# Clamped decays of a chunked scan as ScalarE relus, and one burst of output matmuls per group

### What does this kernel compute?

```python
adt = dt * a                                   # per head
a_cs = cumsum(adt)                             # along the 256 positions
decay = exp(segsum(adt))                       # exp(a_cs[l] - a_cs[s]) where s <= l, else 0
y_diag = einsum('ls,ls,sp->lp', cb, decay, xdt)    # cb = C B^T of the group, xdt = x * dt
y = y_diag + d_skip * x
yg = y * silu(z); yg = yg * rsqrt(mean(yg * yg) + eps) * norm_g     # gated norm over the group
```

### Which lines change?

The 16 `tensor_scalar` decays of a group leave VectorE. ScalarE makes them instead, as `Relu(-CSB + csT)` with a per-partition bias, two heads (four instructions) a step at steps 8 to 11; the exponentials follow in steps 9 and 11 with scale -1 (they were in steps 9 and 13). The DMA of `CSB` is issued one step earlier, at step 5. VectorE's `em g 1` moves from step 14 to 13. TensorE's outputs of all eight heads stand in step 15, with the wait for `em g 1` between the halves.

```diff
         def ssd(g):
-            for _ in range(6):
+            for _ in range(5):
                 yield
...
+            e.wait_ge(*on("read", "xd", g, 1))
             for i in range(2):
                 b = take("ty", g, i)
-                if i == 0:
-                    e.wait_ge(*on("read", "xd", g, 1))
                 e.wait_ge(*on("em", g, i))
...
                 last.then_inc(*up(pe_made, "y_m", g, 2 * i + 1))
-                yield
-                yield
+            yield
...
-            yield
+            e.wait_ge(*on("cs", g))
+            e.wait_ge(*on("csT"))
+            if g > 0:
+                e.wait_ge(*on("y_m", g - 1, 3))
             for i in range(2):
+                for h in range(4 * i, 4 * i + 4):
+                    hh = 8 * g + h
+                    if h % 4 == 2:
+                        yield
+                    e.activation(E2[:, h, 0:256], CSB[:, h, :], ACT.Relu, scale=-1.0,
+                                 bias=csT[:, 0, hh:hh + 1]).then_inc(*up(act_made, "decay", g, i))
+                    e.activation(E2[:, h, 256:384], CSB[:, h, P:T], ACT.Relu, scale=-1.0,
+                                 bias=csT[:, 1, hh:hh + 1]).then_inc(*up(act_made, "decay", g, i))
                 ev = E2[:, 4 * i:4 * i + 4, :].rearrange("p h n -> p (h n)")
                 e.wait_ge(*on("decay", g, i))
-                e.activation(ev, ev, ACT.Exp).then_inc(*up(act_made, "ee", g, i))
-                for _ in range(4):
-                    yield
+                e.activation(ev, ev, ACT.Exp, scale=-1.0).then_inc(*up(act_made, "ee", g, i))
+                yield
...
-            e.tensor_scalar(csT[:, :, :], m[:, 1, :, 0:64], -1.0, None, ALU.mult)
+            e.tensor_copy(csT[:, :, :], m[:, 1, :, 0:64])
...
-        def decay(g, i):
-            for h in range(4 * i, 4 * i + 4):
-                hh = 8 * g + h
-                e.tensor_scalar(E2[:, h, 0:256], CSB[:, h, :], csT[:, 0, hh:hh + 1], 0.0, ALU.add, ALU.min)
-                e.tensor_scalar(E2[:, h, 256:384], CSB[:, h, P:T], csT[:, 1, hh:hh + 1], 0.0, ALU.add, ALU.min)
...
-            e.wait_ge(*on("cs", g))
-            if g > 0:
-                e.wait_ge(*on("y_m", g - 1, 3))
-            decay(g, 0)
             yield
...
                 yield
-                if i == 0:
-                    decay(g, 1)
-                    yield
+            yield
```

More of the change, by code:

```diff
@@ L1598, in dt_task @@
             e.tensor_copy(dtT[:, :, :], m[:, 0, :, 0:64]).then_inc(*up(dve_made, "dtT"))
-            e.tensor_scalar(csT[:, :, :], m[:, 1, :, 0:64], -1.0, None, ALU.mult).then_inc(*up(dve_made, "csT"))
+            e.tensor_copy(csT[:, :, :], m[:, 1, :, 0:64]).then_inc(*up(dve_made, "csT"))
             here(dve_made, "read", "dtT")
             yield
-        def decay(g, i):
-            for h in range(4 * i, 4 * i + 4):
-                hh = 8 * g + h
[L1606 to L1609, removed]
         def ssd(g):
```

### Where does the old version spend its time?

One profiled execution on the slowest core, in us unless ns is written; L12 is line 12 of the kernel. 1 busy time (PEld: TensorE's weight loads), 2 busy tenths in 40 slices (PEclk: granted clock), 3 DMA queues, 4 the chain that ended last, 5 costly groups with the idle time before them and its releaser, 6 DMA issues.

```text
span 2421.9 us, 45332 instructions
## 1 busy us (share of the span) xinstructions
PE 2410.3 (100%) x19568; PEld 2333.9 (96%) x19568; DVE 1571.3 (65%) x2105; ACT 1242.8 (51%) x1427; POOL 89.6 (4%) x68
## 2 busy tenths in 40 slices
PE   9999999999999999999999999999999999999998
PEld 9999999999999999999988899999999999999998
DVE  6778888865577766665575556656655555555556
ACT  5446665654364565554464445445444445455463
POOL 0001000100031000000000000000000000000002
PEclk9999999999999999999999999999999999999999
DMA  7666666657755655547757666666655576655645
GB/s 249 198 194 186 207 189 187 184 185 247 233 165 165 192 166 149 161 151 242 223 192 240 196 197 195 193 185 196 183 190 188 189 237 206 183 172 175 190 158 183
DMA packets 262969, 467.37 MB, mean 193 GB/s; under 512 B 16433, under 2 KB 66161, under 8 KB 260849
## 3 DMA queue, kind: packets, MB, share of 16 engines
q1 hardware_dynamic: 262624, 464.21, 62.2%
q10 hardware_dynamic: 144, 0.26, 0.0%
HBM read 451.64 MB, written 4.26 MB: 188 GB/s over the span
## 4 chain that ended last, share of the span: by engine, by line
PE 97%; DVE 1%; DMA 1%; ACT 1%; issue 0%; ACTq 0%
PE G L676 91%; PE M L676 5%; PE M L689 1%; DMA RAW<-in_ssd_w_in 1%; DVE W L1521 0%; DVE BT L1550 0%; DVE W2m L1521 0%; DVE W0m L1521 0%; DVE E L1606 0%; ACT W0m L1088 0%; DVE E L1647 0%; DVE SZ L1677 0%; DVE E L1608 0%; DVE BT L1543 0%; DVE W L1512 0%
## 5 line engine op out<-in xcount | busy, mean ns | idle before, releaser
L676 PE MATMUL G<-AA,W 128*128 128x256 f32 x7892 | 935.5, 277 | 2.7 <-DVE W L1521 1.6
L676 PEld LDWEIGHTS G<-AA,W 128*128 128x128 f32 x7892 | 913.1, 188 | 8.2 <-issue 3.8
L1521 DVE TENSOR_TENSOR W<-RAW,W 128x1024 fp32r<-128x1024 f32 (+1 forms) x443 | 553.0, 1250 | 359.1 <-ACT W L1088 358.0
L1088 ACT CAST W<-RAW 128x1024 fp32r<-128x1024 f32 (+1 forms) x443 | 461.4, 1047 | 453.1 <-PE G L676 438.8
L676 PE MATMUL G<-AA,WY 128*128 128x256 f32 x2508 | 304.2, 277 | 0.0
L676 PEld LDWEIGHTS G<-AA,WY 128*128 128x128 f32 x2508 | 293.0, 188 | 1.7 <-issue 1.4
L1521 DVE TENSOR_TENSOR WY<-RAW,WY 128x1024 fp32r<-128x1024 f32 (+1 forms) x112 | 140.9, 1260 | 72.9 <-ACT WY L1088 72.8
L676 PE MATMUL G<-W0m,YY 128*128 128x256 f32 x1512 | 183.7, 276 | 0.4 <-DVE W0m L1521 0.2
L676 PE MATMUL G<-W1m,YY 128*128 128x256 f32 x1512 | 182.9, 276 | 0.1
L676 PE MATMUL G<-W,YY 128*128 128x512 f32 x792 | 181.3, 389 | 0.0
L676 PE MATMUL G<-W2m,YY 128*128 128x256 f32 x1488 | 180.4, 276 | 0.0
(11 more groups left out here) (304 smaller groups left out, 2389.8 us busy)
## 6 DMA issues: line engine op xcount, KB each, us to landing
RAW<-in_a_w_in SPq DMA_DIRECT2D x192, 512.0 KB, 4.0
RAW<-in_ssd_w_in SPq DMA_DIRECT2D x160, 512.0 KB, 4.5
RAW<-in_b_w_in SPq DMA_DIRECT2D x128, 512.0 KB, 4.2
RAW<-in_dsa_w_in SPq DMA_DIRECT2D x72, 512.0 KB, 3.7
RAW<-in_ssd_w_out SPq DMA_DIRECT2D x64, 512.0 KB, 4.8
RAW<-in_dsa_w_out SPq DMA_DIRECT2D x64, 512.0 KB, 4.4
RAW<-in_a_w_out SPq DMA_DIRECT2D x64, 512.0 KB, 3.7
RAW<-in_b_w_out SPq DMA_DIRECT2D x32, 512.0 KB, 4.1
```

What stands on the lines that cost most here:

```text
L676: return e.matmul(o, l, r, start=start, stop=stop, skip_group_check=True)
L1088: e.copy(wh[:, 0:n], RAW[:, v % NR, 0:n]).then_inc(*up(cast_done, "cast", v))
L1521: e.tensor_tensor(wl[:, 0:n], RAW[:, v % NR, 0:n], wh[:, 0:n].bitcast(F), ALU.subtract).then_inc(*up(rest_done, "rest", v))
```

### What were the times without the change?

| what | value |
|---|---|
| median of 3 runs | 2423.85 us (2423.4 to 2424.38) |
| the profiled execution | 2423.12 us |
| its span, first to last instruction | 2421.9 us |
| mean granted clock of TensorE | 0.999 of full speed |
| TensorE busy | 2410.3 us |
| VectorE busy | 1571.3 us |
| ScalarE busy | 1242.8 us |

### Faster or slower?

Slower: a run takes 0.88% more time than it did.

The changed kernel takes 2443.55 us (median of 6 runs, 2442.18 to 2451.62) against 2424.06 for the kernel before (6 runs, 2423.09 to 2424.4). The medians differ by 19.5 us, 0.80%; the ratio on record, from all runs, is 1.0088, 95% interval 1.0078 to 1.0098: **slower by 0.8 to 0.9%**. The profiled execution took 2443.43, its span is 2442.2.

A forecast was written before the change was run, and what follows sets the result against it. TensorE's own stream was taken to bound the kernel. Losses of 15.0 us in groups 1 to 6 and 3.0 in group 7, less 0.4 in group 0, make 17.6 on 2423.1: 2440.7 us, range 2428 to 2453.

The forecast's parts named there:

- The bound, and where the change acts: In the mixer TensorE's own instructions set the end; the change can only shorten its stream or make it wait.
- ScalarE's chain, X + 20.8: From X, the start of step 9's relus, ScalarE's queue and VectorE's products make `em g 1` end 20.8 us later.
- The price of the move in engine time: Decays cost 5.7 us a group on ScalarE against 5.0 on VectorE, a loss of 0.7 us of engine time.
- The transfer: Step 8's relus wait for `CSB`, landing at 342.9 in group 4, so X is 346.2; a ScalarE wait of about 2 us.
- Loss per group, 2.5: In each of groups 1 to 6 TensorE loses 2.5 us waiting for the products, 15.0 in all.
- Group 0: No gated norm before it, so the chain is 3.5 us shorter, the burst whole, and 0.4 us is gained.
- Group 7: In the output matrix, units 14 and 16 get late weights through step 12's rest and a cast: 3.0 us lost.
- Halves parted in groups 1 to 6: Sign: output halves over 1 us apart, released by VectorE's product; halves together would show the prediction wrong.
- The weights as what is late next: Late weights were counted in group 7 only, as part of its 3.0 us loss.
- The rival that the cover holds: `em g 1` ready by 363.05 in group 4, so the join gives 3.2 us: 2419.9; chance 0.10.

The follow-up runs named there:

- Experiment 3: The changed kernel with the `CSB` transfer issued at step 2 instead of 5: 2434.7 us, ratio 1.0045 to the kernel before.
- Experiment 4: The changed kernel, relus on ScalarE, with its one burst moved from step 15 to 17 and sums two a step: 2440.28 us, ratio 1.007.
- Experiment 8: The changed kernel with both exponentials at step 11 and `CSB` issued at step 2: 2425.46 us, ratio 1.0007 to the kernel before.
- experiment 2: The kernel before with one burst at step 15, decays left on VectorE: 2443.33 us, ratio 1.008.

### Why the prediction came out as it did

- **The bound, and where the change acts**: as put. TensorE's stream was full, and the loss is TensorE's waiting in the scan.
- **ScalarE's chain, X + 20.8**: 20.76 in group 3. The relus take 500 and 388 ns, where the nearest rows had 495 and 399. There is no table load ahead of a relu, and a silu starts 1.3 us after the end of the relu that stands before its load (308.23 + 0.39 to 309.94). The Trainium skill (ScalarE: Activation LUTs, Table sets: the hidden batching unit) has relu in every set, and the trace agrees; the 2.66 us for a switch on the same page of the Trainium skill (What ACT_TABLE_LOAD costs) are not seen here, the row has half of it.
- **The price of the move in engine time** was misread: 5.7 us on ScalarE was a price in a stream, 5.0 on VectorE a sum of durations that overlap. In a stream VectorE's pair of decays costs 0.46 (149.67 to 150.13 in the trace before), 3.7 a group. The busy times after say the same: a group took 3.5 off VectorE and put 5.6 on ScalarE, a loss of 2.1 and not 0.7. The sum did not rest on it.
- **The transfer**: step 8 waits 2.17 us for it in group 3, 2.0 was forecast. Its issue stands 25.0 us ahead of unit 15 there (290.85 to 313.16 + 2.72), where it stood 21.5 ahead before: 3.5 earlier, 3.7 was forecast. How much of this VectorE's lighter queue gives was an estimate, and no run separates it. Experiment 3 shows that about 1 us of the wait counts, as step 9's cast waits for unit 8 next.
- **Loss per group, 2.5**: 2.44 and 2.43 from groups 1 to 2 and 2 to 3, then 2.99, 3.31 and 3.50; 17.3 for the six groups instead of 15.0. (That is the 20.3 less group 7's 3.1, plus 0.4 for group 0, less 0.3 by which the two traces differ ahead of the scan, each taken from the starts of the same matmul in both traces.) The term that was mis-sized is the transfer in groups 4 to 6. The forecast took the least landing of the rows, 7.9; from its issue to the first relu it is 7.86, 7.89 and 7.85 us in groups 1 to 3, then 8.40, 8.18 and 8.74. ScalarE's first relu in groups 4 to 6:

```profile
350.84 0.51 ACT L1146 ACTIVATE E<-CSB,csT 128x256 f32<-128x256 f32 x1 [2.73 <-DMA CSB<-cs_scratch]
...
403.30 0.51 ACT L1146 ACTIVATE E<-CSB,csT 128x256 f32<-128x256 f32 x1 [2.51 <-DMA CSB<-cs_scratch]
...
455.80 0.51 ACT L1146 ACTIVATE E<-CSB,csT 128x256 f32<-128x256 f32 x1 [3.08 <-DVE SZ L1671]
```

(The last wait is put down to `SZ`, but the relus read `CSB` and do not wait for `SZ`.) With groups 1 to 3 the waits of step 8 are 2.22, 2.21, 2.17, 2.73, 2.51 and 3.08 us; TensorE's first waits in the same groups are 1.38, 1.36, 1.34, 1.89, 1.68 and 2.24, always 0.83 to 0.85 less. So a later landing reached TensorE one for one, about 1.7 us over groups 4 to 6. The smaller part is the clock, which the sum took as full: it fell behind the wait in group 4, whose second half lasts 2.08 instead of 1.54, and in group 6, where from the first half to the next unit it is 4.45 us against 4.28 in group 3: about 0.7 us in these two.
- **Group 0**: whole, one burst of 2.80, a gain of 0.45 where 0.4 was taken. **Group 7**: 3.1 where 3.0 was forecast, with both late weights.
- **Halves parted in groups 1 to 6**: missed for group 6. Its step 13 has no cast, since one of the two `WY` pairs retires there (TensorE's units show `WY` twice in a row up to group 6's outputs and once behind them), so VectorE makes both products in a row and the halves stand together behind one wait of 2.24. The forecast had named this as a sign of being wrong; the loss came by the same chain all the same.
- **The weights as what is late next**: the prediction had them in group 7 alone. Experiment 4 shows them late in the other groups too, hidden behind the wait for the products.
- **The rival that the cover holds** fell by the 4 us that the sum gave: in group 3 the second product ends at 322.76, and TensorE was ready at 318.76 (320.10 less its wait of 1.34). Experiment 8 shows what comes close: a chain shorter by a load and by the transfer's wait.

Not settled is how much of the loss the clock takes in the runs that were not profiled; no run kept the waits and left the clock alone. The six runs go from 2442.2 us at a mean granted clock of 0.999 to 2451.6 at 0.996, so I read the spread of 9 us as the clock's, but that is a reading.

### What carries over to other kernels?

When an instruction moves between engines, busy time is the wrong price: read what stands behind it in the new engine's queue, and when the end of that chain is asked for. Here ScalarE had 19 us of 49 free in each group, and with 16 instructions of 5.6 us in a stream on it the critical engine lost 2.4 to 3.5, because casts that feed TensorE stood behind them and behind a transfer. A change that also brings the request forward spends the same margin twice; make the join where the operands are already there, and look for the next late thing (the weights) before moving the first.

### What did the runs show of the hardware that I had not expected?

TensorE's granted clock does not always stay at 2.4 GHz through such short waits. Stretches of the changed kernel (us; busy us and records of PE, PEld, DVE, ACT, POOL; granted clock; DMA share, GB/s):

```profile
366.00:372.70 6.70, 4.81 (x44) 4.56 (x43) 3.50 (x3) 6.00 (x6) 0.00 (x0) 1.00 0.42 109
372.70:376.10 3.40, 3.00 (x20) 2.08 (x18) 3.40 (x4) 1.04 (x1) 0.00 (x0) 0.50 0.72 223
376.10:380.00 3.90, 3.90 (x39) 3.69 (x36) 2.99 (x4) 0.00 (x0) 0.00 (x0) 0.99 0.72 175
...
420.00:424.00 4.00, 3.03 (x27) 2.83 (x25) 2.33 (x2) 4.00 (x5) 0.00 (x0) 1.00 0.25 87
424.00:428.00 4.00, 2.03 (x21) 1.65 (x23) 4.00 (x4) 1.52 (x2) 0.00 (x0) 1.00 0.72 190
```

Behind the wait of 1.89 us in group 4 it is 0.50 (1.2 GHz) from 372.7 to 376.1, while the outputs run; a half of them takes 2.40 there and 1.54 at the full clock. Around waits of the same kind in group 5 it stays at 1.00. In experiment 4 a unit of 24 matmuls takes 4.53 us behind a wait of 2.08, where others take 3.04; in experiment 3, with no wait over 1.3 us there, the scan's stretch is at 1.00 throughout. The length of the wait alone does not tell: in experiment 2 TensorE waits 2.8 us in each of groups 1 to 5, and over the 3 us from the start of the outputs behind it the granted clock is 0.50, 0.68 and 0.71 in groups 1, 2 and 5, but 1.00 in groups 3 and 4. So a wait of 2 to 3 us once in 50 can cost more than itself, and in some groups only.
